# Two context weights of layer 2 loaded beside layer 1's further blocks, into unused buffers, and their products moved ahead of the first turn of new rows

**Profiler page.** The page is one execution under the profiler, slowest core; times in us unless marked ns, Lnnn a source line. Parts: engine busy times, 40 slices in busy tenths (PEclk is TensorE's granted clock), DMA queues, the critical chain, the costliest instruction groups (busy, mean ns, idle before and its releaser), DMA issues.

```text
span 2008.0 us, 32143 instructions
## 1 busy us (share of the span) xinstructions
PE 1839.5 (92%) x13082; PEld 1241.3 (62%) x13083; DVE 875.6 (44%) x2041; ACT 543.0 (27%) x1035; POOL 457.8 (23%) x523
## 2 busy tenths in 40 slices
PE   6898999879888799999999999999999899998896
PEld 4677788745444588787666678456655555554452
DVE  3155644453231443624776324244444444453337
ACT  4242612411211252524676214011111111110111
POOL 1000000032221100012542000134444444444230
PEclk9999999989999899999999999989999999999997
DMA  9574641489999642153766143379999999999996
GB/s 384 222 270 165 226 156 63 168 302 417 417 417 417 252 165 77 63 120 101 151 141 129 64 178 126 135 295 393 392 366 409 404 408 407 396 383 380 384 375 284
DMA packets 103195, 532.31 MB, mean 265 GB/s; under 512 B 28084, under 2 KB 28388, under 8 KB 48384
## 3 DMA queue, kind: packets, MB, share of 16 engines
q1 hardware_dynamic: 64208, 457.73, 57.7%
q0 software_dynamic: 36256, 64.54, 11.8%
q10 hardware_dynamic: 2576, 7.82, 1.1%
HBM read 524.35 MB, written 51.90 MB: 287 GB/s over the span
## 4 chain that ended last, share of the span: by engine, by line
PE 77%; DMA 12%; DVE 5%; ACT 3%; issue 2%; another core or an unknown queue 0%; SPq 0%; POOL 0%; POOLq 0%; ACTq 0%; DVEq 0%
PE ps L255 32%; PE ps L1774 19%; PE ps L1848 10%; DMA arena<-in_egu 8%; DMA arena<-in_ada 3%; PE ps L1744 3%; PE ps L3254 1%; PE ps L416 1%; PE ps L1835 1%; PE ps L3280 1%; PE ps L1091 1%; PE ps L1097 1%; DMA arena<-y_rows 1%; PE ps L1216 1%; ACT wha L298 1%
## 5 line engine op out<-in xcount | busy, mean ns | idle before, releaser
L1774 PE MATMUL ps<-arena 128*64 128x256 f32 x4096 | 481.7, 388 | 41.6 <-DMA arena<-in_egu 29.9
L1774 PEld LDWEIGHTS ps<-arena 128*64 128x64 f32 x4096 | 299.4, 140 | 240.2 <-issue 57.9
L255 PE MATMUL ps<-arena 128*128 128x256 f32 (+4 forms) x1268 | 313.7, 405 | 9.0 <-DVE arena L1299 3.8
L255 PEld LDWEIGHTS ps<-arena 128*128 128x128 f32 (+1 forms) x1268 | 215.2, 191 | 91.7 <-issue 67.4
L1848 PE MATMUL ps<-arena 128*64 128x512 f32 x1024 | 245.3, 608 | 19.0 <-DVE arena L1827 9.4
L1732 POOL DMA_INDIRECT y_rows<-arena x160 | 164.9, 1031 | 405.4 <-DVE arena L1884 259.2
L1726 POOL DMA_INDIRECT arena<-h_rows,arena x160 | 169.4, 1058 | 276.2 <-DVE arena L1718 116.5
L1822 ACT ACTIVATE arena<-ps 128x256 f32<-128x256 f32 (+1 forms) x96 | 33.5, 349 | 670.9 <-PE ps L1774 367.3
L1843 DVE COPY arena<-ps 128x256 f32<-128x256 f32 (+1 forms) x96 | 36.5, 380 | 363.8 <-PE ps L1835 315.1
L3218 POOL DMA_DIRECT2D arena<-in_nabias x160 | 85.9, 544 | 276.0 <-PE ps L3078 150.3
L1848 PEld LDWEIGHTS ps<-arena 128*64 128x64 f32 x1024 | 67.0, 137 | 115.6 <-issue 110.1
(11 more groups left out here) (447 smaller groups left out, 2632.7 us busy)
## 6 DMA issues: line engine op xcount, KB each, us to landing
arena<-in_egu SPq DMA_DIRECT2D x204, 1024.0 KB, 14.0
arena<-in_ed SPq DMA_DIRECT2D x102, 1024.0 KB, 8.2
arena<-in_ada SPq DMA_DIRECT2D x48, 1024.0 KB
arena<-in_win SPq DMA_DIRECT2D x37, 1024.0 KB
arena<-y_rows SPq DMA_DIRECT2D x20, 1024.0 KB
arena<-in_nabias POOLq DMA_DIRECT2D x96, 128.0 KB, 5.6
arena<-in_wout SPq DMA_DIRECT2D x8, 1024.0 KB
h_rows<-arena ACTq DMA_DIRECT2D x8, 512.0 KB, 3.0
```

The costliest lines, as they stand in the source:

```text
L255: z = pe.matmul(o, l, r, start=start and i == 0, stop=stop and i == len(pairs) - 1, skip_group_check=check)
L1774: z = pe.matmul(b[64 * j:64 * j + 64, 256 * s:256 * s + 256], XV[:, c, 64 * h:64 * h + 64], wk(k)[:, j * 256:j * 256 + 256], start=k == 0, ...
```

**Starting point.**

| what | value |
|---|---|
| median of 3 runs | 2007.09 us (2004.03 to 2008.08) |
| the profiled execution's own time, and its span | 2010.13 us, 2008.0 us |
| TensorE busy | 1839.5 us, 92% of the span |
| VectorE, ScalarE, GpSimd busy | 44%, 27%, 23% |
| chain of waits, by engine | TensorE 77%, DMA 12%, VectorE 5%, ScalarE 3% |

**Computes.**

```python
def hybrid_layer(x, c, ctx, c_ctx, ...):               # the second block
    h = modulate(rms_norm(x, norm_mix_g), sh_mix, sc_mix)
    p_in = h @ w_in + b_in
    ...
    hc = modulate(rms_norm(ctx, norm_mix_g), mod_ctx[:d], mod_ctx[d:])     # 256 rows
    c_tiny = hc @ w_in[:, COL_TK:COL_NQ] + b_in[COL_TK:COL_NQ]
    c_na = hc @ w_in[:, COL_NK:COL_GA] + b_in[COL_NK:COL_GA]
    nk_c = c_na[..., :NA_WIDTH].reshape(b, ctx_len, NA_HEADS, NA_HEAD_DIM)
    nv_c = c_na[..., NA_WIDTH:].reshape(b, ctx_len, NA_HEADS, NA_HEAD_DIM)
    ...
def reference(...):
    x = first_block(x, ...)
    return second_block(x, c_2, ctx_2, ...)
```

**Change tried.** Weights 4 and 11 are issued right behind 13 and 14, inside the function that serves the further blocks, into slots 2 and 5 of the ring; the read-back of tile 0 moves from slot 2 to another buffer, and weight 12 has one of its own. TensorE does the tiny product and the first half of 11 before the turn of tile 0, and the second half of 11 and the two halves of 12 behind the turns 0, 1 and 2. The context products go round six PSUM banks where they had four.

```diff
-        def sp_further(sp, w, x, L):
+        def sp_further(sp, w, x, L, between):
             fw = [ring.turn(L.st, ("w", q), ("over",)) for q in range(6)]
             w.wait_ge(*x.st.to("tab"))
             w.wait_ge(*x.st.to("nov"))
+            n = 0 if book.counting else sp_further_first(sp, x, L, fw)
+            between()
             if book.counting:
                 return
-            n = sp_further_first(sp, x, L, fw)
             sp_further_rest(sp, x, L, fw, n)
...
-        RES1 = [2, 3, NS + 5, NS + 6]
+        RES1 = [NS + 7, 3, NS + 5, NS + 6]
...
-        CTXJ, CTXS = [13, 14, 4, 11, 12], [4, 5, NS + 7, NS + 8, NS + 7]
+        CTXJ, CTXS = [13, 14, 4, 11, 12], [4, 5, 1, 2, NS + 8]
...
             CTXS[0:2] = [i for i in ring.order if i in (0, 1, 4, 5)][0:2]
+            CTXS[2:4] = [i for i in ring.order[-9:] if i in (0, 1, 2, 4, 5) and i not in CTXS[0:2]][0:2]
...
-            sp_further(sp, w, xa, fa)
+            def between():
+                for c in range(2, 4):
+                    sp_ctx(sp, w, c)
+            sp_further(sp, w, xa, fa, between)
...
             for t in range(4):
-                if 1 <= t < 3:
-                    sp_ctx(sp, w, t + 1)
+                if t == 2:
+                    sp_ctx(sp, w, 4)
...
         def pe_l2(pe, w):
             TB1[:] = [4, 5]
-            CB[:] = [0, 1, 2, 3]
+            CB[:] = [0, 1, 2, 3, 6, 7]
             pe_ctx_tokm(pe, w, 13)
             pe_ctx_tokm(pe, w, 14)
+            pe_ctx_tiny(pe, w)
+            pe_ctx_feat(pe, w, 11, (0,))
             pe_tile_turn(pe, w, nx, 0, scr3)
-            pe_ctx_tiny(pe, w)
+            pe_ctx_feat(pe, w, 11, (1,))
             pe_tile_turn(pe, w, nx, 1, scr3)
-            pe_ctx_feat(pe, w, 11)
+            pe_ctx_feat(pe, w, 12, (0,))
             pe_tile_turn(pe, w, nx, 2, scr3)
-            pe_ctx_feat(pe, w, 12, (0,))
+            pe_ctx_feat(pe, w, 12, (1,))
             pe_tile_turn(pe, w, nx, 3, scr3)
-            pe_ctx_feat(pe, w, 12, (1,))
...
             for i in range(23):
                 sp_weight(sp, w, w2, i, SRC2[i], width2(i), ("lo", i, 1))
-                if i == 0:
-                    sp_ctx(sp, w, 4)
```

More of the change, by code:

```diff
@@ L2418, in sp_xa @@
                 sp_ctx(sp, w, c)
-            sp_further(sp, w, xa, fa)
+            if not book.counting:
+                assert sorted(CTXS[0:4]) == [1, 2, 4, 5], CTXS
+            def between():
+                for c in range(2, 4):
+                    sp_ctx(sp, w, c)
+            sp_further(sp, w, xa, fa, between)
             w.wait_ge(*fa.st.to("over"))
```

**Predicted.** Bounds: tile 0's read-back and VectorE/ScalarE hand-overs until the first turn, dense TensorE from the last. 2007.1 + 6.2 (banks) + 2.7 (clock) = 2016, less perhaps one given back: 2015.0 us, range 2009.5 to 2019.0.

**After the run.** About level: a run takes 0.43% more time than it did.

The changed kernel takes 2015.22 us, the median of 20 runs, against 2007.09 us for 20 runs of the kernel before: a ratio of 1.0043 with a 95% interval of 1.0032 to 1.0054. By that ratio it is slower by 8.6 us (6.4 to 10.8); the two medians lie 8.1 us apart. The profiled execution has a span of 2011.8 us.

What follows compares the result with a forecast made beforehand.

Steps and rivals of the forecast that it cites:

- 11.5 us of products would be put into a gap of 7: TensorE before the first turn: 14's end at 685.04 plus 11.5 us of work puts that turn near 696.6, 4.6 later.
- the later turns would then wait for ScalarE instead of TensorE: Tiles behind the first turn: they slip in order behind ScalarE and VectorE; last turn 1 us later, near 718.7.
- the projection would start 6.2 us later, for the banks: First projection: banks 6 and 7 come free after ScalarE's late copies of 11; start near 728.1 instead of 721.85.
- the clock: TensorE behind its idle stretch of some 8 us: about 5.4 us at half clock again, costing 2.7 us.
- later stages give back about 1 us: Stages after the projection: they return perhaps one us of the loss, from 2016 to 2015.0 us.
- The way to the other side: Tiles hide the late first turn, 11's copies come early; projection near 717 us, 5 earlier: 2002 us; faster by over 0.2%: 0.07.

Runs made afterwards that it cites:

- both edits: The changed kernel with the first projection in banks 2 and 3 and the loads of weights 4 and 11 behind tile 0's read-back: 2008.19 us, ratio 1.0006.

**Why the prediction was right.**

The prediction said 2015.0 us, and 2015.22 us was measured; the mechanism was the forecast one. The main cause of the loss is the PSUM banks. The change lets the context products go round six banks where they had four, so that weight 11's two key halves land in banks 6 and 7 (the products ahead of them take 0 to 3); layer 2's first projection is written to take just these two, and a bank that is used anew must first be copied out. ScalarE makes that copy at the end of its list for the stage, and the projection started 9.58 us behind the last turn, after a wait of 8.51 us that this copy ended. With the projection put into banks 2 and 3, and the rest of the change kept, the time was 2006.76 us, ratio to the kernel before 0.9998 (0.9984 to 1.0012); with the six banks alone put into the kernel before, it was 2015.74 us, ratio 1.0046. The whole change gave 1.0043.

- The prediction said that 11.5 us of products would be put into a gap of 7, so that the first turn goes out 4.6 us late. Measured from the start of the first context product, it went out at 25.74 us where it was at 21.03: 4.7 late.
- It said that the later turns would then wait for ScalarE instead of TensorE, and the last turn would come 1 us later. It came 0.92 us later (47.64 against 46.72), and ScalarE ended the wait of each of the last three turns, 6.7 us in all.
- It said that the projection would start 6.2 us later, for the banks. It started 6.33 us later (57.22 against 50.89).
- The term that was mis-sized is the clock: 2.7 us were put down for a stretch at the lower clock behind the idle one, by the 5.4 us that followed the gap before the first turn. Behind the new gap, of 8.51 us, the projection ran at the lower clock for 3.4 us only (725.2 to 728.6), and the end of the dense stretch (the last bias matmul of the layer's first five weights, 788.27 us before, 793.07 after) lies 7.75 us later against the same start: 7.75 - 6.33 = 1.4 us for the clock. The same working gives 1.5 us in the trace with the loads put behind the read-back (8.02 - 6.50) and 2.4 us in that with the six banks alone (9.55 - 7.18), so the size varies from one execution to the next, and 2.7 lies above all three. That TensorE falls to its lower clock when it idles is also what the Trainium skill says (TensorE: Matmul & The Clock Gate, section "Part 1: The HAM clock gate"); the trace agrees with a granted clock of 0.54 from 718 to 724 us, where TensorE did nothing.
- It let later stages give back about 1 us. No run shows that: what follows the dense stretch took 1218.8 us after the change and 1219.8 before, but it lies anywhere from 1217.8 to 1223.6 in the six traces. With the clock at its measured size it wasn't needed: 6.33 + 1.4 = 7.7 us, against 8.6 (6.4 to 10.8) measured. That the forecast came within 0.3 us is partly luck: a clock term 1.3 us too large and a give-back of 1 us that nothing shows nearly cancel.
- The way to the other side was that the tiles hide the late first turn and the copies come early, for 2002 us. When the bank wait was taken away the projection did start 2.18 us behind the last turn, as that way has it (4.17 before), but the kernel only came back level with the kernel before. In that trace the last turn came 2.62 us late (49.34 against 46.72), and what the shorter tail gave, 4.17 - 2.18 = 1.99 us, was spent on it. Of the 2.62 us the late first turn is not the only cause: TensorE's clock fell during the products ahead of that turn, which took 27.59 us where the changed kernel took 25.91, 1.7 us of it. In the changed kernel's own trace the last turn is 0.92 us late; with that and the tail of 2.18 the projection would start about 1 us earlier than before, an estimate that no trace shows. So why the two kernels are level is open in part: a gain of 1 us lies inside the interval of the ratio, and the clock fell there in two of the four traces with the new order, too few to say how often it does.

Not seen beforehand: the two loads, issued beside layer 1's last fetches, doubled the time of those to 6.5 us, and the read-back of the first tile went out 2.7 us later. It cost nothing that could be measured: with the loads issued behind that read-back the fetches took 3.4 us again, but the kernel still 2015.1 us, since the first turn waits for TensorE's products and not for its rows (it went out at 25.91 us, against 25.74). That transfers issued by different engines end up on the same 16 DMA engines and interleave is what the Trainium skill says (DMA: Bandwidth & Descriptors, section "Issuing engines are not separate DMA queues"); these fetches, issued by GpSimd, agree: 6.5 us beside the added loads that SyncE issued, 3.4 with the loads moved away.

Why the filled gap gives so little even without the bank wait: VectorE and ScalarE work the tiles through in order, and each tile's list on ScalarE holds the copies of the tile turned before. From first to last turn they need 21.9 us in every trace with the new order (21.90 or 21.91 in all four). Before, it was 25.7 us, with TensorE's products in between; but the first turn was 4.7 to 6.4 us earlier (the 6.4 with the clock's 1.7 us in it). TensorE's gap ahead of the first turn was slack of an engine whose next work starts the critical hand-over, so filling it with more than fits delays that hand-over.

**What to carry to other kernels.**

Before a product is moved forward, or its buffers are rotated more widely, look up who takes each bank next, and where in its engine's list the copy stands that frees it: here the copies came last on ScalarE, and one line that only widened a rotation cost about 9 us (ratio 1.0046). The Trainium skill's rule to evacuate PSUM promptly (PSUM — Partial Sum Buffer, section "Summary: rules for kernel authors") points the same way. Here a bank that was evacuated last stood behind the 8.51 us wait; giving the projection other banks took the wait away, and an earlier copy was not tried. And work for an idle gap should be shorter than the gap, when the work behind the gap starts a serial chain on other engines: 11.5 us in a gap of 7 made the chain start late by the difference, 4.7 us, and with the bank wait gone the kernel was level with the kernel before, not faster.

**What the runs showed of the hardware.**

The clock also fell while the records show TensorE busy all the time. In the run with the projection in banks 2 and 3, products 13, 14, the tiny one and half of 11 follow one another without a pause, but took 27.59 us where the changed kernel took 25.91:

```profile
670.83 27.59 PE L255 MATMUL ps<-arena 128*128 128x256 f32 x132 [2.60 <-issue]
```

Busy time by window of that run (stretch and its length; busy time and records of TensorE, weight load, VectorE, ScalarE and GpSimd; then granted clock, DMA share, GB/s):

```profile
688.00:690.00 2.00, 2.00 (x17) 1.61 (x16) 1.97 (x2) 0.00 (x0) 0.00 (x0) 1.00 1.02 430
690.00:692.00 2.00, 2.00 (x17) 1.87 (x17) 0.70 (x2) 1.20 (x3) 0.00 (x0) 1.00 1.01 414
692.00:694.00 2.00, 2.00 (x12) 1.75 (x12) 1.82 (x3) 1.77 (x3) 0.00 (x0) 0.84 1.01 426
694.00:696.00 2.00, 2.00 (x6) 1.53 (x6) 1.08 (x4) 0.85 (x3) 0.00 (x0) 0.50 1.01 422
696.00:698.00 2.00, 2.00 (x9) 1.68 (x8) 1.82 (x2) 0.00 (x0) 0.00 (x0) 0.80 0.89 369
```

From 688 to 692 us stand mostly the short matmuls of the tiny values (64 columns each); right behind them the clock is at 0.50, its lower level of 1.2 GHz, for a few microseconds. The run with both edits shows it too (27.59 us, and 0.50 from 692 to 694 us). In the run with six banks alone the turn behind the same product took 1.97 us where it took 1.09 before, at 0.61 from 703 to 705 us. The changed kernel's own trace shows 1.00 in that place, so it does not happen each time, and a change of 1 to 2 us in this stretch of one trace can be the clock alone. Whether the short matmuls bring it about was not tried; three traces show only that it came right behind them.
